# First head: four late-modulation units in a slot of the weights tile, summed between the other steps

**Profile.** How to read it: one execution, slowest core, us unless ns; L and a number is a source line. 1 busy time by engine, 2 the same in 40 slices (tenths; PEclk the granted TensorE clock), 3 DMA queues, 4 the chain that set the end, 5 groups by cost and what they waited for, 6 DMA issues and landing times. The chain is left out here.

```text
span 872.9 us, 7927 instructions; the slowest of 8 cores (863.2 to 872.9 us)
## 1 busy us (share of the span) xinstructions
PE 688.1 (79%) x2656; PEld 427.6 (49%) x2656; DVE 571.0 (65%) x1400; ACT 214.8 (25%) x411; POOL 217.7 (25%) x187
## 2 busy tenths in 40 slices
PE   6889995899999799979982986767677676676664
PEld 1268894688885588758661332324242322222221
DVE  1365359989884757579749776666666576655554
ACT  2365201212114510588622020202020201000001
POOL 0011220626151000000004443333333243333320
PEclk9999998899999999999996999999999999989998
DMA  8993657555546931589947999999999999999994
GB/s 276 342 297 108 186 163 235 210 184 197 210 188 208 336 158 49 193 287 316 339 183 261 332 345 343 336 328 336 344 343 321 341 343 340 333 338 342 344 329 166
DMA packets 37497, 236.36 MB, mean 271 GB/s; under 512 B 6224, under 2 KB 6608, under 8 KB 10960
## 3 DMA queue, kind: packets, MB, share of 16 engines
q0 software_dynamic: 19008, 134.23, 45.1%
q1 hardware_dynamic: 17296, 96.38, 32.7%
q10 hardware_dynamic: 1152, 5.24, 1.9%
HBM read 235.29 MB, written 0.54 MB: 270 GB/s over the span
## 5 line engine op out<-in xcount | busy, mean ns | idle before, releaser
L1794 PE MATMUL pr_acc<-pr_row,pr_diagonal 128*128 128x512 f32 x512 | 257.2, 632 | 121.6 <-DVE pr_diagonal L1731 117.9
L1580 POOL DMA_INDIRECT pr_row<-in_experts,pr_expert x124 | 136.9, 1104 | 416.5 <-PE pr_acc L1794 209.3
L1794 PEld LDWEIGHTS pr_acc<-pr_row,pr_diagonal 128*128 128x128 f32 x512 | 90.1, 194 | 285.0 <-DVE pr_diagonal L1731 212.4
L1721 DVE SCALAR_TENSOR_TENSOR pr_row<-pr_row,h 128x1024 f32<-128x1024 f32 x128 | 156.7, 1224 | 101.1 <-DMA pr_row<-in_experts,pr_expert 100.8
L1564 ACT ACTIVATE pr_acts<-pr_dots 128x1 f32<-128x1 f32 x128 | 25.9, 203 | 305.9 <-DVE pr_row L1721 305.9
L1731 DVE TENSOR_SCALAR pr_diagonal<-ident,pr_acts,pr_gates 128x128 f32<-128x128 f32 x128 | 49.0, 383 | 35.0 <-ACT pr_acts L1564 34.8
L349 DVE SCALAR_TENSOR_TENSOR conv<-padded,taps,conv 128x128 f32<-128x128 f32 x240 | 68.5, 366 | 0.0
L269 PE MATMUL at_k_bank<-h_hi,st_hi 128*128 128x512 f32 x128 | 53.2, 416 | 7.7 <-DVE at_tmp L668 6.4
L689 DVE SCALAR_TENSOR_TENSOR st_raw<-st_raw,c_row 128x1024 f32<-128x1024 f32 x32 | 49.2, 1587 | 10.4 <-DMA st_raw<-in_w_mod_late 10.4
L270 PE MATMUL at_k_bank<-h_lo,st_hi 128*128 128x512 f32 x128 | 51.5, 402 | 0.0
L271 PE MATMUL at_k_bank<-h_hi,st_lo 128*128 128x512 f32 x128 | 51.4, 401 | 0.0
(11 more groups left out here) (294 smaller groups left out, 993.5 us busy)
## 6 DMA issues: line engine op xcount, KB each, us to landing
st_raw<-in_w_mod_late SPq DMA_DIRECT2D x16, 1024.0 KB, 7.1
mod_space<-in_w_mod SPq DMA_DIRECT2D x8, 1024.0 KB, 17.0
st_raw<-in_w_glu SPq DMA_DIRECT2D x8, 1024.0 KB, 6.5
st_raw<-in_w_query SPq DMA_DIRECT2D x5, 1024.0 KB, 13.3
st_raw<-in_w_k SPq DMA_DIRECT2D x4, 1024.0 KB, 6.6
st_raw<-in_w_q SPq DMA_DIRECT2D x4, 1024.0 KB, 6.5
st_raw<-in_w_g SPq DMA_DIRECT2D x4, 1024.0 KB, 6.3
st_raw<-in_w_conv_o SPq DMA_DIRECT2D x4, 1024.0 KB, 9.1
```

The lines of the kernel that those rows point to most:

```text
L1580: nc.gpsimd.indirect_dma_start(rows[at % RING], None, a["experts"], bass.IndirectOffsetOnAxis(ap=expert[:, ORDER[at]:ORDER[at] + 1], axis= ...
L1721: v.scalar_tensor_tensor(out=u, in0=u, scalar=1.0, in1=h2[:], op0=ALU.mult, op1=ALU.mult, accum_out=dots[:, slot:slot + 1]).then_inc(dotte ...
L1794: nc.tensor.matmul(acc[half][:], diagonal[at % DIAGONALS][:], rows[at % RING][:, D + half * HALF:D + (half + 1) * HALF], start=(at == 0), ...
```

**Old kernel.**

- time, median of 3 runs (lowest to highest): 875.35 us (873.89 to 876.23)
- the profiled execution's own time: 874.76 us
- its span on the slowest core (core 2); the other cores: 872.9 us; 863.2 to 872.2 us
- busy share of the span: PE, DVE, ACT, POOL: 79%, 65%, 25%, 25%
- PE busy in 97 to 133 us, 133 to 175 us, 175 to 262 us (core 2): 35.70, 27.96, 86.39 us
- mean granted clock of PE in the same stretches: 1.00, 0.84, 0.98
- a late-modulation unit's load, issue to landing, median: 7.1 us
- expert stage, from about 430 us on: DMA share: 0.93

**Reference program.**

```python
def reference(x, c, ctx, c_ctx, w_mod, b_mod, norm_gain, w_in, ...):      # D_MODEL 1024, SEQ 1024, CTX_LEN 256
    mod_lat = silu(c) @ w_mod + b_mod            # six vectors of 1024; four of them (g1, sh2, sc2, g2) are used late
    sh1, sc1, g1, sh2, sc2, g2 = split(mod_lat, 6)
    hc = modulate(rms_norm(ctx, gain[0]), csh1, csc1)
    h = modulate(rms_norm(x, gain[0]), sh1, sc1)
    # mixer: q, k, v, gates = h @ w_in; rotary on q and k; 4 heads of retention in both directions,
    # started from the context's final states; GLU -> depthwise conv (31 taps) -> layer norm -> silu -> pointwise
    y = mixer(h, w_in, ...)
    lat = x + g1 * rms_norm(y, gain[1])
    h = modulate(rms_norm(lat, gain[2]), sh2, sc2)
    # peer: top 16 of 128 x 128 experts in each of 8 heads, their rows gathered from memory
    return lat + g2 * rms_norm(peer(h, ...), gain[3])
```

**Patch.** The late-modulation units 0 to 3 no longer take turns in the three slots. They share one slot of their own, the first 2,048 columns of the tile `weights`, which is not yet in use as such during the first head. Their loads are spread between those of the queries, the second gate unit and the keys of head 1. ScalarE makes `c_row` ready before the heads' loop rather than within head 0. VectorE sums unit 0 before the last low parts, units 1 and 2 before the rotation of the queries, and unit 3 behind it. In head 1, units 4 and 5 are summed at its start rather than behind the weighing.

```diff
--- before.py
+++ after.py
@@ -102,24 +102,30 @@
 
 
     RAWS, MORE, HALVES = 3, 2, 4
-
-    def __init__(self, nc, p, parts, plan, token_scale):
+    ASIDE = [("mod", n) for n in range(4)]
+    ASIDE_SLOT = RAWS + MORE
+
+    def __init__(self, nc, p, parts, plan, token_scale, weights):
         self.nc, self.token_scale = nc, token_scale
         self.numbers = [number for (_, number), _, _ in plan]
         self.units, self.kinds = [unit for _, unit, _ in plan], [kind for _, _, kind in plan]
         self.index = {name: n for n, (name, _, _) in enumerate(plan)}
         self.raw = [p.sb(f"st_raw{b}", [P, UNIT]) for b in range(self.RAWS)]
+        self.raw += [None] * self.MORE + [weights[:, b * UNIT:(b + 1) * UNIT] for b in range(self.MORE)]
 
         self.slot, self.former, self.nth_there = [], [], []
-        holds = [None] * self.RAWS
+        holds, last_in = [None] * self.RAWS, {}
         for n in range(len(plan)):
             if n in (self.index[MIX_ORDER[0]] + self.RAWS, self.index[WEIGHTS_DONE]):
                 holds += [None] * self.MORE
-            b = min(range(len(holds)), key=lambda b: -1 if holds[b] is None else holds[b])
+            aside = plan[n][0] in self.ASIDE
+            b = self.ASIDE_SLOT if aside else min(range(len(holds)), key=lambda b: -1 if holds[b] is None else holds[b])
             self.slot.append(b)
-            self.former.append(holds[b])
+            self.former.append(last_in.get(b))
             self.nth_there.append(self.slot.count(b))
-            holds[b] = n
+            last_in[b] = n
+            if not aside:
+                holds[b] = n
 
         self.hi = [parts.sb(f"st_hi{b}", [P, UNIT // 2], F32R) for b in range(self.HALVES)]
         self.lo = [parts.sb(f"st_lo{b}", [P, UNIT // 2], F32R) for b in range(self.HALVES)]
@@ -128,10 +134,10 @@
         self.low = [p.sem("st_low_pool"), p.sem("st_low_dve")]
         self.pe_read, self.dve_read = p.sem("st_pe_read"), p.sem("st_dve_read")
 
-    def extend(self, p, weights):
-
-        self.raw += [p.sb(f"st_raw{self.RAWS + b}", [P, UNIT]) for b in range(self.MORE)]
-        self.raw += [weights[:, b * UNIT:(b + 1) * UNIT] for b in range(self.MORE)]
+    def extend(self, p):
+
+        for b in range(self.RAWS, self.RAWS + self.MORE):
+            self.raw[b] = p.sb(f"st_raw{b}", [P, UNIT])
 
     def is_split(self, n):
         return self.kinds[n] in ("split", "both", "tokens")
@@ -237,7 +243,7 @@
 def plan_units(a):
 
     sources = {"k": ("w_k", "both"), "q": ("w_q", "pe"), "glu": ("w_glu", "pe"), "mod": ("w_mod_late", "dve")}
-    order = [("k", 0), ("glu", 0)] + run_of("q", 0, HEADS - 1) + [("glu", 1), ("k", 1)] + run_of("mod", 0, 3)
+    order = [("k", 0), ("glu", 0), ("q", 0), ("mod", 0), ("q", 1), ("q", 2), ("mod", 1), ("q", 3), ("mod", 2), ("glu", 1), ("mod", 3), ("k", 1)]
     for h in range(1, HEADS):
         if h > 1:
             order += [("k", h)]
@@ -553,6 +559,8 @@
             for g in range(KT, 2 * KT, 2):
                 context_value(g)
             roots[2].on_scalar(act)
+            act.wait_ge(c_row_loaded, 16)
+            s.activation(c_row[:], c_row[:], ACT.Silu).then_inc(c_row_ready, 1)
             for h in range(HEADS):
 
                 stream.wait_read(act, unit["k", h])
@@ -573,8 +581,6 @@
                     act.wait_ge(lg_ready, 1)
                 decays(h)
                 if h == 0:
-                    act.wait_ge(c_row_loaded, 16)
-                    s.activation(c_row[:], c_row[:], ACT.Silu).then_inc(c_row_ready, 1)
                     for b in range(2):
                         copy_q(b)
                 else:
@@ -763,6 +769,8 @@
             for g in range(KT + 1, 2 * KT, 2):
                 context_value(g)
             scale(2)
+            dve.wait_ge(c_row_ready, 1)
+            sum_mod(0)
             for g in range(2 * KT, 3 * KT):
                 low_part(g)
             dve.wait_ge(turn_loaded, 16)
@@ -770,27 +778,29 @@
             for h in range(HEADS):
                 if h == 0:
                     turn_keys(0, 0)
+                    sum_mod(1)
+                    sum_mod(2)
                     rotate_own()
+                    sum_mod(3)
                     turn_keys(0, 1)
                     stream.split_low(v, dve, unit["k", 1], 1)
-                    dve.wait_ge(c_row_ready, 1)
-                    for n in range(4):
-                        sum_mod(n)
                     continue
-                if h:
-
-                    dve.wait_ge(glu_used, 2 * h)
-                    step(h, 0)
-
-                    weigh(h - 1)
+                if h == 1:
+                    sum_mod(4)
+                    sum_mod(5)
+
+                dve.wait_ge(glu_used, 2 * h)
+                step(h, 0)
+
+                weigh(h - 1)
+                if h > 1:
                     sum_mod(4 * h)
                     sum_mod(4 * h + 1)
-                    step(h, 1)
+                step(h, 1)
                 turn_keys(h, 0)
                 sum_mod(4 * h + 2)
                 sum_mod(4 * h + 3)
-                if h:
-                    step(h, 2)
+                step(h, 2)
                 turn_keys(h, 1)
                 if h + 1 < HEADS:
                     stream.split_low(v, dve, unit["k", h + 1], 1)
@@ -1809,11 +1819,11 @@
         slots = Pool(nc, keep)
         with ExitStack() as mixer:
             q = Pool(nc, mixer)
-            stream = Stream(nc, slots, q, plan_units(a), rstd)
+            flat = weights[:].rearrange("p h t n -> p (h t n)")
+            stream = Stream(nc, slots, q, plan_units(a), rstd, flat)
             own = q.sb("own", [P, KT, WIN])
 
 
-            flat = weights[:].rearrange("p h t n -> p (h t n)")
             last = (HEADS - 1) * TILES * P
             q_own, q_t = flat[:, 2 * D:3 * D], flat[:, last:last + D]
             tokens = mixer.enter_context(ExitStack())
@@ -1830,7 +1840,7 @@
             attend(nc, a, stream, ones[:], ident[:], c_silu, c_row, mod_space, h_hi, h_lo, h_ctx, rstd, own, branch, weights, q_own, q_t, late, cols)
             tokens.close()
             r = Pool(nc, keep, "right")
-            stream.extend(r, flat)
+            stream.extend(r)
             lat1, h2 = r.sb("lat1", [P, D]), r.sb("h2", [P, D])
             h2_t = r.sb("h2_t", [P, KT, P])
             keys, keys_loaded = r.sb("keys", [P, SIDES, N_KEYS]), r.sem("keys_loaded")
```

**Outcome.** New time over old: 0.9896, so faster.

The kernel takes 866.21 us (median of 4 runs, 866.17 to 867.72), against 875.79 us (873.89 to 876.45) for the kernel before, measured together. The ratio is 0.9896, with a 95% interval of 0.9882 to 0.991: 9.6 us faster. The profiled execution took 867.72 us.

A forecast was written before the change was run, and what follows sets the result against it. TensorE sets the pace and is starved once: 15.4 us to gain on core 2, perhaps 13 on core 4, less 2 to 4 given back, leaves about 10.5, most reaching the end. Predicted 864.8 us, range 859.5 to 871.5.

The forecast's parts named there:

- the gain: TensorE at head 1's gate unit and turned keys: both waits and their low clock go, 15.4 us on core 2.
- what is given back: Loads between those of the queries and head 1's keys: TensorE starved or clocked lower there, costing 2 to 4 us.
- each sum waits for a load that waits for a slot: VectorE's four sums: begun only at 112.00 us, convolution at 133.14; named as the one root of both TensorE waits.
- perhaps 13 us: Gain on core 4, nearly as slow as core 2, from 10.7 us of idle PE at a clock of 0.84.
- The way to slower: One-slot loads delay head 1's keys; PE stands still 14 us or more before 125 us: about 878 us; slower 0.05.

**Why the prediction was right, and where it was off.**

The forecast was 864.8 us, 10.5 us less than before, for one reason: TensorE starved once, between 135 and 155 us, behind four sums of the late modulation (units 0 to 3) that VectorE began only at 112 us. It came to 9.6 us less (875.79 to 866.21 us). The cause was named rightly. The two terms of the sum, the gain and what is given back, were both too small, and their errors nearly cancelled.

**The cause.** The four units' loads took turns in three slots with the queries, gate units and keys. On core 2 the third of them could be issued only at 120.07 us, when TensorE had read head 1's keys, so VectorE reached the convolution at 133 us. A gate unit's load got its slot only when the fourth sum was done, at 133.24 us, and TensorE waited 4.48 us for it; the turned keys that TensorE needed next came at 153 us, after 6.44 us of waiting. The change gives these loads a place of their own and issues the first at 51 us and the last at 103 us (core 4). Both waits are gone on all eight cores. With the four units left out of the kernel before, the mean span of a core fell by 15.4 us; with only their arithmetic cut from 1,024 to 8 columns it fell by 2.1 us. So the cost was the loads with their order and slots, and the sums' own products hardly counted. The forecast named this root ("each sum waits for a load that waits for a slot"), and it held.

**The gain, too small for the core that counted.** For core 2 the forecast summed 15.4 us: 4.48 us of waiting for the gate unit, 6.44 us for VectorE, and some 4.5 us of low clock in and behind them. That kind of sum, waits plus what the restart at low clock costs, is confirmed. From head 0's first scores to the mixer core 2 took 149.8 us, and a core takes 129.1 us with the four units left out, which is 20.7 us less; 4.6 us of that belong to a third starvation that the forecast did not count, at the border of heads 1 and 2 (a wait of 2.82 us and context keys of 8.91 us and not 7.12), and 16.1 us are left for the two that it did. But the forecast then went on with "perhaps 13 us" for core 4, from its 10.7 us of idle time. There the same terms give 4.48 and 5.93 us of waiting and again some 4.6 us of low clock, 15 us in all, and against the kernel without the units core 4 had 17.6 us to lose (146.7 against 129.1 us).

**What was given back, too small as well.** The forecast took off 2 to 4 us for TensorE "starved or clocked lower", and looked for it in the first head only. There it is 2.2 us on the mean core and 3.6 us on core 4 (head 0's scores start at 122.8 us and not 119.2). But another 4.4 us go on the mean core at the border of heads 1 and 2, which no sentence of the forecast named: 2.9 to 3.1 us of waiting for VectorE on every core, and on six of them context keys at low clock, 8.8 to 10.2 us against 7.1 us. Before, only core 2 had this wait. On core 4 it is 2.92 us and 1.78 us of low clock, 4.7 us. So there 17.6 us less 3.6 and 4.7 us give 9.3 us, and at the mixer's start core 4 is 9.4 us earlier; the forecast had 13 us less 2 to 4. That the two sums end so close is luck.

**Where that wait comes from.** In head 1 VectorE sums two units and runs the last 20 taps of the convolution between its first and its second turned keys. This takes some 10 us by the durations of its instructions when nothing disturbs them (four products of 1.22 us and taps of 5.3 us), 13.4 to 15.5 us on seven cores of the kernel before (18.8 us on core 2, the one with the wait), and 17.9 us on all eight of the kernel after. The taps alone took 5.94 to 9.13 us before and 10.15 to 12.88 us after, because more of GpSimd's decays, key rotation and split falls on them. The change brought that about. GpSimd's work starts 8 to 12 us after VectorE has weighed the scores (core 4: 9.6 us before, 10.4 us after), since the distances that it needs are loaded behind the weighing. By summing units 4 and 5 ahead of the weighing the change moved the taps closer to its end: they follow it after 12.7 us and not 19.7 us on core 4, and so meet GpSimd's rotation and split (146.39 to 159.24 us). With units 4 and 5 put back behind the weighing the taps took 5.6 to 7.0 us and TensorE did not wait there for more than 1.1 us. The four cores with a granted clock of 1.00 there then took 129.6 us on the mean from the first scores to the mixer, against 134.1 us for the kernel after and 129.1 us without the units. There is no time of the whole kernel for this run, and it was not measured beside the kernel after, so that it is the faster kernel is likely and not shown. With the taps moved ahead of two sums VectorE's stretch fell from 17.9 to 15.7 us and the wait under 1 us on all cores as well, but three cores then waited 2.7 to 5.2 us a head later, and the time was 869.75 us. On two cores of that run the taps still took 11.2 us and the wait went all the same, so what TensorE waits for is the end of the whole stretch, not the taps by themselves.

**The own slot.** The forecast treated the slot and the new placing as one. With the slot taken away and unit 0 summed somewhat later, the kernel took 877.41 us against 879.33 us for the kernel before. The new places alone move the stall into the queries, whose loads then wait for slots: the stretch from the first scores to the mixer is 8.2 us shorter on the mean core, but the first scores start 8.7 us later, and with the slot only 2.2 us later.

**Slowest core against mean core.** The forecast took core 4 as the measure since it had less to gain (10.7 us of idle time) than core 2. It was the slowest in two of the four executions, and core 5 or 7 in the others, so which core counts is not fixed. The measured fall of the median, 9.6 us, is more than the mean core's 7.2 us in the traces. A second session gave 865.9 and 869.9 us against 875.5 us, or 5.6 to 9.6 us: part of the close hit is luck.

**The way to slower.** Feared was a chain of one-slot loads that holds back head 1's keys by 14 us or more. The chain is there: VectorE waits 5.5, 7.8 and 3.7 us for units 1, 2 and 3, and the load of head 1's keys is issued at 103.65 us (core 4) and not at 92.54 (core 2 before). But TensorE needs them only at 114 us, and the 1.28 us that it waits there on core 4 are for the turned keys.

**What to carry to other kernels.**

When units of different urgency share slots and one in-order queue, look at which slot each late unit waits for and who frees it: shortening the work on the unit gained little here (2.1 us), taking the units out of the rotation gained 7 of the 15.4 us that leaving them out gave. When work moves to another place, list what starts a fixed time behind it on every other engine: here a block of GpSimd's work came to lie over a run of VectorE's short instructions because 7 us between them had been taken out. In a program whose slowest core sets the time, count a removed wait only when it is gone on all cores, and read the waits of more than one core to the end of the stage: the wait that limited this change stood already on one core of the kernel before.

**What the runs showed of the hardware.**

VectorE's instructions stretch while GpSimd works, and by how much depends on which of them meet it. The 20 taps (128 x 128, both inputs in SBUF) take 5.34 us alone and 12.85 us over about 9 us of GpSimd's work: 0.8 us lost for each us. Four products of the sums (128 x 1024, both inputs in SBUF), alone 1.22 us each, took 1.46, 2.30, 2.29 and 1.54 us over about 7 us of it: 0.4 us lost for each us. GpSimd's side is the mirror: a piece of its key rotation took 1.26 us with VectorE idle, 1.35 us over the taps and 2.27 us over the sums. The turning of keys, which reads one input from PSUM, is not touched. Timeline of DVE, core 4 of the kernel after, while GpSimd splits weights (114.11 to 116.46 us):

```profile
113.61 0.74 DVE L672 SCALAR_TENSOR_TENSOR at_tmp<-at_k_bank,at_key_shift,at_turn 128x512 f32<-128x512 f32 x1
...
114.92 0.74 DVE L674 SCALAR_TENSOR_TENSOR at_tmp<-at_k_bank,at_key_shift,at_turn 128x512 f32<-128x512 f32 x1
115.58 1.96 DVE L223 TENSOR_TENSOR st_lo<-st_raw,st_hi 128x1024 fp32r<-128x1024 f32 x1
```

Each product of the turning takes 0.74 us as always, and the split behind them, with both inputs in SBUF, takes 1.96 us and not 1.22. The Trainium skill, "SBUF — State Buffer", section "Who interferes with whom", says that a VectorE instruction with two SBUF inputs contends with a GpSimd instruction that reads SBUF, and that one with at most one, outside the two-port modes, does not; by that rule, the traces agree. The same section calls the port pair that the two engines share an exclusive lock. With a lock held for whole instructions, short ones and long ones could well give way to GpSimd in unequal parts; that is a reading, since no run here looks at one pair of instructions by itself.
